# Merge gates of an encoder layer as a 2x2 block product with seven products

### What is the reference?

```python
hproj = x @ w_in[l]                      # 512 x 2048 times 2048 x 11280
na_qkv, ml_q, ml_k, ml_v, ml_o, ml_gates, merge_g = jnp.split(hproj, IN_SPLIT_POINTS, axis=-1)
y_na = neighborhood_attention(...)       # 16 heads x 64
y_ml = mlstm_branch(...)                 # 4 heads x 256
g_na, g_ml = jnp.split(jax.nn.sigmoid(merge_g), 2, axis=-1)     # merge_g: 512 x 4096
mixed = g_na * (y_na @ w_branch_na[l]) + g_ml * (y_ml @ w_branch_ml[l])
x = layer_norm(DEEPNORM_ALPHA * x + mixed @ w_out[l], ln1_g[l], ln1_b[l])
f = conv_glu(x, ffn_w_up[l], ffn_conv_w[l], ffn_conv_b[l], ffn_w_down[l])
x = layer_norm(DEEPNORM_ALPHA * x + f, ln2_g[l], ln2_b[l])
```

### What does the change do?

The 4096 gate columns are taken as 16 steps of one 128-column block for each of the two gates. In a step the weights form 2x2 quadrants (two halves of the 2048 rows, two gates) and x forms 2x2 quadrants (two halves of the channels, two halves of the tokens); seven products of 1024 rows and 256 tokens replace eight. The four sums of quadrants of x are made on VectorE during attention, the weight sums per step on VectorE, and one of them by a DMA that adds. Since the sums of x take the place of the branch inputs in SBUF, the results of mLSTM and attention go to DRAM and are read back and split when the gates end. Gates go to DRAM after the sigmoid and are read back for the mix. The branch products follow in 64 units. The last pair of heads of attention is worked off one head at a time between the first products, and the odd steps use other PSUM banks than the even ones. Loops over attention and merge are unrolled.

```diff
+x_sum = sb("x_sum", [P, 4, 8, 2, 256], 96 * K, F32R)
+gw_tiles = [sb(f"gw{n}", [P, 2, 8, P], at * K, F32R) for n, at in enumerate((16, 24, 160))]
+def x_op(o, k):
+    if o >= 3: return x_sum[:, o - 3, k, :, :]
+    kb, t = ((k + 8, 0), (k + 8, 1), (k, 0))[o]
+    return x_hl[:, :, kb, t * 256:(t + 1) * 256]
+def gate_bank(step, n): return ((0, 1, 2), (4, 3, 5))[step % 2][n]
 # SyncE
+def gate_quadrants(step):      # four loads of 512 KB into gq[step % 2]
+    ...
+for step in range(KB):
+    gate_quadrants(step)
+    if step >= 3: store_gates(step - 3)
 # GpSimd queue
+def store_head(h):
+    pool.wait_ge(s["y_mul"], h * 2 + 3)
+    pool.dma_start(y_dram[:, bass.ds(h * 2, 2), :], yt[:, :, :]).then_inc(s["y_stored"], 16)
+def add_upper(step):
+    ...
+    pool.dma_start(gq[step % 2][1][:, :, :], ..., accum_op=ALU.add).then_inc(gt1_in[step % 2], 16)
+pool.dma_start(y_raw[2][:, :, :], y_dram[:, 8:12, :]).then_inc(y_in[2], 16)
+pool.wait_ge(g_out[0], 16 * (KB // 2 + 1))
+pool.dma_start(y_raw[3][:, :, :], y_dram[:, 12:16, :]).then_inc(y_in[3], 16)
 # ScalarE
+def gate_hi(n):
+    step, i = divmod(n, 7)
+    src = gate_quad(step, (0, 1, 1, 2, 0, 3, 1)[i])
+    ...
+        act.wait_ge(s["g_used"], FROM["g_used"] + n - 2)
+    nc.scalar.activation(gate_part(n, 0), src, ACT.Copy).then_inc(s["g_hi"], 1)
+def gate_seed(step): ...       # PSUM to PSUM; gate_p5, gate_u2, gate_u3, gate_lows: PSUM to SBUF
+def y_hi(j):
+    act.wait_ge(y_in[j // 2], Y_FROM[j // 2] + 16)
+    act.wait_ge(s["g_used"], FROM["g_used"] + 7 * (KB - 1) + (2, 5)[j // 4])
+    nc.scalar.activation(y_split(j)[0], y_part(j), ACT.Copy).then_inc(s["yhi_done"], 1)
 # VectorE
-def y_low(): ...               # split of the mLSTM result, per head; y_out: of attention
+def x_sums(k):
+    x7, xr = x_f32[:, :, k, 256:512], x_raw_sums
+    if k: dve.wait_ge(s["xs_lo_done"], FROM["xs_lo_done"] + k)
+    nc.vector.tensor_tensor(xr[:, 0:2, :], x7, x_f32[:, :, k + 8, 256:512], ALU.subtract)
+    glink(nc.vector.tensor_tensor(xr[:, 2:4, :], x7, x_f32[:, :, k, 0:256], ALU.subtract))
+    ...                        # six more of 128x256
+def gate_lo(n): ...            # 128x1024, source minus high part
+def gate_form(step, j): ...    # one 128x1024 sum of two quadrants, j = 1, 2, 3
+for i in range(1, 4):
+    sums = range(3 * i - 3, min(3 * i, 8))
+    na_units(ub, 0, softmax(i - 1, 1, 1))
+    na_units(ub, 1, plus({2 * n: [lambda k=k: x_sums(k)] for n, k in enumerate(sums)}, both(i, 0),
+                         {2 * n + 1: [lambda k=k: x_sums_lo(k)] for n, k in enumerate(sums)}))
+    ...
+tail = softmax(3, 1, 0)
+hooks = plus({2: tail[0], 4: tail[2], 6: tail[1], 9: tail[3]}, ...)
+for step in range(KB):
+    for i in range(7):
+        if i == 0 and step: ml_c22(step - 1)
+        if i == 2 and step: na_sum(step - 1)
+        if n: gate_lo(n)
+        if i in (1, 2, 3): gate_form(step, i)
+        if i == 1 and step: ml_c12(step - 1)
+        if i == 2 and step: ml_sum(step - 1)
+        do(hooks, n)
 # TensorE
-for k in range(8):
-    four_by_one(ub, 12 * half + k, k % 4, KB, ps[:, k // 4, :], xt_hi, xt_lo)
+def gate_block(n, k, part):
+    step, i = divmod(n, 7)
+    bank, a = gate_bank(step, BANK[i]), x_op(OPS[i], k)
+    if part == 0:
+        return mm(bank_halves(bank), gw(n)[:, 0, k, :], a, start=i < 2 and k == 0, stop=False, ...)
+    return mm(ps[:, bank, 0:256], gw(n)[:, 1, k, :], a[:, 0, :], start=False, stop=k == 7, ...)
+na_values(3, 0)
+tail = attend(3, 1, 0)
+hooks = plus({0: tail[0], 5: tail[4], 10: tail[5]}, {12: [lambda: na_values(3, 1, 6)]})
+for step in range(KB):
+    for i in range(7):
+        pe.wait_ge(s["g_hi"], FROM["g_hi"] + n + 1)
+        ...                    # waits for seed, copies and sums of the step
+        for part in range(2):
+            if part: pe.wait_ge(s["g_lo"], FROM["g_lo"] + n + 1)
+            for k in range(8): last = gate_block(n, k, part)
+        last.then_inc(s["g_used"], 1)
+        do(hooks, n)
+for n, (m, branch, kq) in enumerate(BRANCH):
+    ...
+    if m < 2: pe.wait_ge(s["ylo_done"], 4 * branch + 2 * kq + 2)
+    four_by_one(U_MG, n, kq, 8, ps[:, 2 * (m % 4) + branch, :], y_hi, y_lo)
```

More of the change, by code:

```diff
@@ L70 @@
 U_MG = U_NA + 4 * 24
-U_LAST = U_MG + (KB // 2 - 1) * 24
-U_END = U_MG + KB * 12
+U_END = U_MG + KB * 4
+N_G = 7 * KB
+BRANCH = [(2 * i + half, branch, kq) for i in range(KB // 2)
+          for half, branch in (((0, 0), (1, 0), (0, 1), (1, 1)) if i == 0 else ((0, 0), (0, 1), (1, 0), (1, 1))) for kq in range(2)]
+LAST_UNIT = [max(n for n, (b, _, _) in enumerate(BRANCH) if b == m) for m in range(KB)]
 OPS = (2, 3, 4, 0, 5, 6, 1)
@@ L445, in _ @@
-            with sp.Fori(0, KB // 2 - 1) as i:
-                for half in range(2):
-                    for k in range(8):
[L448 to L456, removed]
+            def gate_quadrants(step):
+                for q, last_use in ((0, 4), (3, 5), (1, 6), (2, 6)):
+                    if step == 0:
+                        sp.wait_ge(w_lo_ready, RAW + U_MG - 8 + 2 * ((0, 3, 1, 2).index(q) + 1))
+                    elif step == 1:
+                        if q == 0:
+                            sp.wait_ge(s["xs_lo_done"], FROM["xs_lo_done"] + 8)
+                        elif q == 1:
+                            sp.wait_ge(unit_used, U_MG + HL)
+                        elif q == 2:
+                            sp.wait_ge(s["smx_done"], 16)
+                    else:
+                        sp.wait_ge(s["g_lo"], FROM["g_lo"] + 7 * (step - 2) + last_use + 1)
+                    if (step, q) == (1, 1):
+                        src = win[0:1024, C_MERGE + D + step * P:C_MERGE + D + (step + 1) * P].rearrange("(a b p) c -> b p a c", a=4, b=2)
+                        for b in range(2):
+                            sp.dma_start(x_free[:, 1, 0:4, 256 + b * P:256 + (b + 1) * P],
+                                         src[b]).then_inc((gq_in[1][1], x_in[1])[b], 16)
+                        continue
+                    first = C_MERGE + D * (q % 2) + step * P
+                    sp.dma_start(gq[step % 2][q][:, :, :],
+                                 wk[:, 8 * (q // 2):8 * (q // 2) + 8, first:first + P]).then_inc(gq_in[step % 2][q], 16)
@@ new lines, in store_gates @@
+            def store_gates(step):
+                sp.wait_ge(s["g_na_sg"], FROM["g_na_sg"] + step + 1)
+                sp.wait_ge(s["g_ml_sg"], FROM["g_ml_sg"] + step + 1)
+                sp.dma_start(g_dram[step].rearrange("p (j t) -> p j t", j=4),
+                             x_free[:, (step + 1) % 2, 4:8, 256:512]).then_inc(g_out[step % 2], 16)
+            for step in range(KB):
+                gate_quadrants(step)
+                if step >= 3:
+                    store_gates(step - 3)
@@ L458, in w_quadrants @@
+            store_gates(KB - 3)
+            sp.wait_ge(s["g_lo"], FROM["g_lo"] + 7 * (KB - 1))
+            for n, (m, branch, kq) in enumerate(BRANCH):
+                w = (wbm, wbn)[branch]
+                unit(w[:, 4 * kq:4 * kq + 4, m * P:(m + 1) * P], "p (k c) -> p k c", U_MG, n, k=4)
+                if n == RAW - 1:
+                    store_gates(KB - 2)
+                elif n == RAW + 1:
+                    store_gates(KB - 1)
             def w_quadrants(step):
@@ L599, in _, with decay_row @@
             pool.wait_ge(s["cols_done"], 1)
-            with pool.Fori(0, ML_H) as h:
+            def decay_row(h):
                 pool.wait_ge(s["w_done"], h * 4 + 1)
@@ L610, in _, with load_gates @@
             load_table(0)
+            store_head(ML_H - 1)
             for i in range(1, 4):
+                store_pair(i - 1, 0)
                 pool.wait_ge(s["smx_done"], 4 * i)
                 load_table(i)
+                store_pair(i - 1, 1)
+            def add_upper(step):
+                pool.wait_ge(gq_in[step % 2][1], gq_count(step))
+                first = C_MERGE + step * P
+                if step == 1:
+                    pool.wait_ge(x_in[1], 32)
+                    src = win[0:1024, first:first + P].rearrange("(a b p) c -> b p a c", a=4, b=2)
+                    for b in range(2):
+                        pool.dma_start(x_free[:, 1, 0:4, 256 + b * P:256 + (b + 1) * P], src[b],
+                                       accum_op=ALU.add).then_inc((gt1_in[1], s["r_in"])[b], 16)
+                    return
+                pool.dma_start(gq[step % 2][1][:, :, :], win.rearrange("(k p) c -> p k c", p=P)[:, 0:8, first:first + P],
+                               accum_op=ALU.add).then_inc(gt1_in[step % 2], 16)
+            add_upper(0)
+            store_pair(3, 0)
+            add_upper(1)
+            add_upper(2)
+            store_pair(3, 1)
+            pool.wait_ge(s["ypv_done"], 8)
+            pool.wait_ge(s["y_stored"], FROM["y_stored"] + 16 * 12)
+            for n in range(2):
+                pool.dma_start(y_raw[n][:, :, :], y_dram[:, 4 * n:4 * n + 4, :]).then_inc(y_in[n], 16)
+            for step in range(3, KB):
+                add_upper(step)
```

(271 more changed lines are left out.)

225 lines of the change are left out of this document (132 added, 93 removed).

### What does the profiler show before the change?

How to read it: one execution, slowest core, us unless ns; L and a number is a source line. 1 busy time by engine, 2 the same in 40 slices (tenths; PEclk the granted TensorE clock), 3 DMA queues, 4 the chain that set the end, 5 groups by cost and what they waited for, 6 DMA issues and landing times.

```text
span 2761.8 us, 37351 instructions
## 1 busy us (share of the span) xinstructions
PE 2705.5 (98%) x13541; PEld 2286.8 (83%) x13541; DVE 1911.9 (69%) x2537; ACT 1298.1 (47%) x1791; POOL 228.5 (8%) x300
## 2 busy tenths in 40 slices
PE   9999999999999999999988999999999999999996
PEld 7888888888888888888876888888888888888885
DVE  5465454555443333335898999999999998888788
ACT  4444443443432232223446666666666664444444
POOL 2000001110100000001001111111111101000000
PEclk9999999999999999999997999999999999999998
DMA  5333333332334444447626677777777768457453
GB/s 164 96 88 85 89 90 94 81 87 74 90 84 122 122 125 122 131 135 283 246 84 171 159 216 195 195 190 209 198 203 183 199 184 320 159 209 266 140 204 107
DMA packets 474276, 428.13 MB, mean 155 GB/s; under 512 B 16040, under 2 KB 417756, under 8 KB 469920
## 3 DMA queue, kind: packets, MB, share of 16 engines
q1 hardware_dynamic: 400272, 301.05, 35.7%
q0 software_dynamic: 70688, 120.09, 16.8%
q10 hardware_dynamic: 3184, 5.24, 0.5%
HBM read 362.33 MB, written 64.01 MB: 154 GB/s over the span
## 4 chain that ended last, share of the span: by engine, by line
PE 94%; DVE 4%; ACT 1%; DMA 0%; issue 0%; ACTq 0%; SPq 0%; DVEq 0%
PE ps L2355 20%; PE ps L2039 14%; PE ps L2041 14%; PE ps L2040 14%; PE ps L2357 10%; PE ps L2306 6%; PE ps L2308 6%; PE ps L2307 6%; PE ps L2033 1%; PE ps L2254 1%; DVE aop L1755 1%; PE ps L2234 0%; DVE dw L1602 0%; DVE racc L2011 0%; DMA raw<-in_w_in 0%
## 5 line engine op out<-in xcount | busy, mean ns | idle before, releaser
L1231 DVE TENSOR_TENSOR wlo<-raw,whi 128x512 fp32r<-128x512 f32 x416 | 287.1, 692 | 626.9 <-ACT whi L749 624.1
L2355 PE MATMUL ps<-aop,uw 128*128 128x512 f32 x2408 | 607.9, 394 | 6.8 <-DVE aop L1755 6.2
L749 ACT ACTIVATE whi<-raw 128x512 fp32r<-128x512 f32 x416 | 260.8, 630 | 723.7 <-PE ps L2041 719.7
L2039 PE MATMUL ps<-xt_hi,whi 128*128 128x512 f32 x1408 | 555.0, 394 | 1.3 <-DVE wlo L1231 1.3
L2041 PE MATMUL ps<-xt_hi,wlo 128*128 128x512 f32 x1408 | 549.5, 390 | 0.0
L2040 PE MATMUL ps<-xt_lo,whi 128*128 128x512 f32 x1408 | 549.5, 390 | 0.0
L2355 PEld LDWEIGHTS ps<-aop,uw 128*128 128x128 f32 x2408 | 434.6, 190 | 84.9 <-DVE aop L1755 6.9
L1602 DVE TENSOR_TENSOR uw<-quad,uw 128x1024 fp32r<-128x1024 f32 x301 | 368.0, 1223 | 55.0 <-ACT uw L1017 53.3
L1017 ACT ACTIVATE uw<-quad 128x1024 fp32r<-128x1024 f32 x301 | 318.2, 1057 | 85.2 <-PE ps L2357 75.1
L2357 PEld LDWEIGHTS ps<-aop,uw 128*128 128x128 f32 x2408 | 330.5, 191 | 24.5
L2357 PE MATMUL ps<-aop,uw 128*128 128x256 f32 x2408 | 337.4, 283 | 0.0
(11 more groups left out here) (291 smaller groups left out, 3352.5 us busy)
## 6 DMA issues: line engine op xcount, KB each, us to landing
raw<-in_w_in SPq DMA_DIRECT2D x352, 256.0 KB, 2.8
quad<-in_ffn_w_up SPq DMA_DIRECT2D x172, 512.0 KB, 3.8
region<-in_ffn_w_down SPq DMA_DIRECT2D x32, 1280.0 KB, 9.3
a_dram<-ah SPq DMA_DIRECT2D x20, 1792.0 KB, 9.4
aopb<-a_dram POOLq DMA_DIRECT2D x28, 1280.0 KB, 7.8
quad<-in_ffn_w_up POOLq DMA_DIRECT2D x43, 512.0 KB, 6.8
w_region<-in_w_out SPq DMA_DIRECT2D x16, 1024.0 KB, 8.3
m_dram<-mh POOLq DMA_DIRECT2D x8, 1792.0 KB, 6.8
```

What stands on the lines that cost most here:

```text
L749: nc.scalar.activation(whi[:, k % HL, :], raw[:, k % RAW, :], ACT.Copy).then_inc(w_hi_ready, 1)
L1231: nc.vector.tensor_tensor(wlo[:, k % HL, :], raw[:, k % RAW, :], whi[:, k % HL, :].bitcast(F32), ALU.subtract).then_inc(w_lo_ready, 1)
L2039: mm(o, a_hi, b_hi, start=first, stop=False)
L2355: return mm(ps[:, bank, :], uw[:, n % 3, 0, k, :], a.rearrange("p h t -> p (h t)"), start=i < 2 and k == 0, stop=False, skip_group_check=True)
```

### What were the times without the change?

| | |
|---|---|
| median of 3 runs | 2763.63 us (2763.36 to 2763.83) |
| profiled execution, span | 2761.8 us |
| TensorE matmul busy | 2705.5 us (98%) |
| VectorE busy | 1911.9 us (69%) |
| ScalarE busy | 1298.1 us (47%) |
| share of the chain that ended last | PE 94%, DVE 4%, ACT 1% |
| ScalarE, 128x512 high part, 128x1024 high part | 630 ns, 1057 ns |
| VectorE, 128x512 low part, 128x1024 low part of the up projection | 692 ns, 1223 ns |

### What did the forecast say?

TensorE was taken to set the time around the change. From 2763.6 us, 34.6 us less for the gate products and 7 us more for seams gave 2736 us, range 2726 to 2753.

### What happened to the run time?

The edit saved 1.2% of the run time.

The kernel after takes 2730.06 us (median of 4 runs, 2728.61 to 2730.14), the kernel before, beside it, 2763.49 us. The ratio is 0.9879, 95% interval 0.9865 to 0.9893: 33.4 us, or 1.2%, faster. The profiled execution has a span of 2728.5 us.

What follows compares the result with a forecast made beforehand.

Steps and rivals of the forecast that it cites:

- TensorE bounds the merge, so fewer columns are less time: Merge stretch: TensorE is busy for all of 100 us at a granted clock of 1.00, so it sets the time.
- A gate product costs what a product of the up projection costs, 2.80 us: Gates: 112 products at 2.80 us, 313.6 us, replace 128 units at 2.72 us, 348.2 us; 34.6 us less.
- No steady wait from the larger splitting work: Gate steps: seven half splits and three quadrant sums per step on VectorE cause TensorE no steady wait.
- The way to the other side: Each gate step waits some 2.4 us on the form-split-product chain; 38 us eat the gain, 2767 us; slower had chance 0.05.
- Seams of 7 us: Waits from sums of x in attention, last softmax in first gate steps, and token mixing read-back: 7 us for all.
- The read-back and split of the token mixing results: End of the last gate step: results come back from DRAM and are split; counted within the 7 us of seams.
- The sums of x hold TensorE up a little: Attention: eight short VectorE operations and a split, 5 us, eight times; three sets may each hold TensorE up a little.

### Why was the prediction right?

The change made the kernel 33.4 us faster, because TensorE, which bounds the merge, runs seven products per gate step in place of eight. With the second product of each step run twice, and nothing else changed, 41.6 us came back, and the kernel was 8.8 us slower than before the change. Eight products of the new form cost 9.3 us more than the eight units that they stand for (357.5 against 348.2 us), which accounts for that; the rest of the change, the order of the stages and the ways through DRAM, gains nothing by itself.

The steps of the prediction:

- **TensorE bounds the merge, so fewer columns are less time.** Right. It was busy for all of a 100 us window in the merge before and is so in the gate steps after.
- **A gate product costs what a product of the up projection costs, 2.80 us.** Right: 97 steady products took 270.95 us, 2.793 us each. The gates went from 348.2 to 312.9 us, 35.3 us less, where 34.6 us were forecast. This is not the eighth that the count of products suggests, which would be 43.5 us. A product streams as many columns as a unit did, 6144, but in 16 matmuls in place of 12: half of them have only 256 columns, and these cost about 120 ns each against 227 ns for 512. With large and small matmuls alternating, eight pairs still took 2.77 us, so it is hardly a matter of order.
- **No steady wait from the larger splitting work.** Right. With three of the seven low halves computed twice, VectorE rose from 72.9 to 90.8 us of 100 and the time stayed at 2730.2 us. The way to the other side, a wait of 2.4 us in each gate step and 2767 us, did not occur: TensorE has no wait at all in the steady steps. (The 2767 us also left out the 7 us of seams; with them it is 2774 us.)
- **Seams of 7 us.** This term, for which the prediction worked out no parts, was about twice too large. Attention took 1.7 us more and the merge gave back 1.7 us, 3.4 us together. The largest single piece is 1.2 us, in the second gate step, where the copy that seeds a bank stood behind a softmax on ScalarE. The prediction looked for it in VectorE's queue, and that had a part: just before, ScalarE had waited 2.5 us for a sum from there. The read-back and split of the token mixing results cost nothing: the first branch matmul followed the last product at once.
- **The sums of x hold TensorE up a little.** They did so by one wait of 0.3 us, but by luck of size rather than by plenty of room. The eight operations and the split were estimated at 5 us together and take 3.9 and 1.2 us. With the eight operations made twice the kernel took 20.3 us longer, two waits of 8.6 us among them. Of 11.7 us added to a set of three sums, only some 3 us found idle time.

Two smaller differences were in no term: 1.0 us at the start, before any changed work of the merge, and 0.4 us behind it. Between the profiled spans the gain is 33.3 us where 27.6 us were forecast. The 5.7 us are the seams (3.6 us), these two differences (1.4 us) and the products (0.7 us). The 1.0 us goes with the clock in the first 100 us (see the last section); the change touches nothing there, so it is luck. What the rest of the 1.7 us in attention consists of was not taken apart.

The Trainium skill, TensorE: Matmul & The Clock Gate, section "Back-to-back issue gap", gives the gap of an isolated matmul as columns over 2.4 GHz plus 2.5 ns, which comes by estimate to 215.8 ns for 512 columns and 109.2 ns for 256. For a sustained stream of weight loads and matmuls, which is what runs here, the same section has about 131 ns for 512 columns. The trace agrees with neither: it has about 227 and 120 ns for these float32r matmuls, some 11 ns above the formula and far above 131 ns.

### What carries over to other kernels?

When an engine is busy for all of a stretch, a cut of its work is priced from the start-to-start pace of the very form that the new work has; here a measured product of the same shape in another stage gave the term within 0.7 us, where the ratio of the counts would have been off by 8 us. The added work on other engines is judged place by place: the same VectorE had at least 18 us of 100 to spare in the gate steps and some 3 us in each of two short stretches of attention. Doubling a cost in place shows how much room is left, which a trace without waits cannot.

### What did the runs show of the hardware?

A weight load of a small matmul takes 190 ns on average, and a matmul of 256 columns holds TensorE for only about 120 ns. Still the loads did not set the pace, in either order: in the kernel after, eight loads of small matmuls take 1.13 us together, less than eight times 190 ns, so they overlap one another.

```profile
900.07 1.13 PEld L2594 LDWEIGHTS ps<-x_sum,gw 128*128 128x128 f32 x8
```

The stretch from 80 to 100 us, which the change hardly touches, differed between profiles in TensorE's granted clock (the third number from the right). Why it differed for the same work is not shown. The windows of the kernel before, of the kernel after, and of the run with one product twice:

```profile
80.00:100.00 20.00, 19.44 (x100) 16.01 (x101) 7.12 (x14) 6.54 (x9) 1.11 (x2) 0.83 0.42 119
```

```profile
80.00:100.00 20.00, 18.98 (x104) 15.77 (x105) 7.64 (x15) 7.67 (x11) 1.11 (x2) 0.91 0.43 124
```

```profile
80.00:100.00 20.00, 19.38 (x113) 16.18 (x114) 7.93 (x16) 7.28 (x10) 1.11 (x2) 1.00 0.45 133
```

The first score matmul of mLSTM starts at 122.7, 121.7 and 119.7 us in the three. So up to 3 us of a difference between two profiles can come from there, and the 2.9 us by which the alternating order was faster are not safely its own: its profile, too, has 1.00 in this window. After the wait of 8.6 us in the run in which VectorE makes the sums of x twice, pairs of small score matmuls started 0.21 us apart, where 0.12 us is usual. The granted clock there is 0.50, which is TensorE at the lower of its two clock levels, 1.2 GHz in place of 2.4 GHz:

```profile
578.00:580.00 2.00, 2.00 (x24) 2.00 (x20) 0.01 (x1) 0.00 (x0) 0.00 (x0) 0.50 0.96 263
```
